# Handing the normalised input over block by block, and reordering ScalarE's work around the value product, in a two-layer hybrid decoder step

**Trace summary.** One profiled execution on the slowest core, in us unless ns is written; L12 is line 12 of the kernel. 1 busy time (PEld: TensorE's weight loads), 2 busy tenths in 40 slices (PEclk: granted clock), 3 DMA queues, 4 the chain that ended last, 5 costly groups with the idle time before them and its releaser, 6 DMA issues.

```text
span 2130.8 us, 31954 instructions
## 1 busy us (share of the span) xinstructions
PE 1996.9 (94%) x13986; PEld 1859.1 (87%) x13986; DVE 899.7 (42%) x1268; ACT 595.6 (28%) x835; POOL 672.1 (32%) x322
## 2 busy tenths in 40 slices
PE   7999998699899999999999989977999999999996
PEld 7997775599599999999999968757977999999996
DVE  5627776432424320332345567744333433113324
ACT  4114521132333221222321263212323322122221
POOL 2333012333033434333433310134320333343432
PEclk9999899799999999999999999988999999999998
DMA  5422223534322222222253222235252222222221
GB/s 189 133 90 71 92 67 137 189 140 174 124 70 80 80 81 91 87 80 86 84 182 123 80 91 79 94 129 233 80 198 90 70 90 80 80 91 88 80 84 70
DMA packets 65122, 226.55 MB, mean 106 GB/s; under 512 B 11044, under 2 KB 13768, under 8 KB 62808
## 3 DMA queue, kind: packets, MB, share of 16 engines
q1 hardware_dynamic: 64984, 224.52, 30.2%
HBM read 207.19 MB, written 13.76 MB: 104 GB/s over the span
## 4 chain that ended last, share of the span: by engine, by line
PE 89%; DVE 7%; ACT 2%; issue 1%; POOL 1%; DMA 0%; DVEq 0%; ACTq 0%; SPq 0%
PE PS L597 87%; DVE CY L1561 1%; DVE XL L1393 1%; DVE CY L1562 1%; POOL VB L274 1%; PE PS L809 1%; ACT XH L1071 1%; ACT V L1071 0%; PE PS L862 0%; DVE VB L274 0%; DVE RS L1403 0%; DVE S L1988 0%; ACT PX L1071 0%; DVE GT L1576 0%; DVE CY L1556 0%
## 5 line engine op out<-in xcount | busy, mean ns | idle before, releaser
L1035 POOL TENSOR_TENSOR WL<-RAW,WH 128x1024 fp32r<-128x1024 f32 (+1 forms) x244 | 596.8, 2446 | 1111.4 <-ACT WH L1071 1111.4
L597 PE MATMUL PS<-XH,WH 128*128 128x288 f32 x2880 | 623.0, 298 | 31.1 <-DVE XL L1393 15.8
L597 PE MATMUL PS<-XL,WH 128*128 128x288 f32 x2880 | 618.7, 296 | 0.0
L597 PE MATMUL PS<-XH,WL 128*128 128x288 f32 x2880 | 618.4, 297 | 0.0
L1071 ACT ACTIVATE WH<-RAW 128x1024 fp32r<-128x1024 f32 x244 | 258.8, 1060 | 1014.4 <-PE PS L597 1007.2
L597 PEld LDWEIGHTS PS<-XH,WH 128*128 128x128 f32 x2880 | 466.5, 190 | 36.1 <-issue 16.6
L597 PEld LDWEIGHTS PS<-XH,WL 128*128 128x128 f32 x2880 | 466.0, 189 | 0.0
L597 PEld LDWEIGHTS PS<-XL,WH 128*128 128x128 f32 x2880 | 465.9, 189 | 0.0
L597 PE MATMUL PS<-HH,WH 128*128 128x288 f32 x704 | 151.1, 296 | 3.6 <-DVE FT L2056 3.6
L597 PE MATMUL PS<-HL,WH 128*128 128x288 f32 x704 | 150.8, 296 | 0.0
L597 PE MATMUL PS<-HH,WL 128*128 128x288 f32 x704 | 150.7, 296 | 0.0
(11 more groups left out here) (249 smaller groups left out, 2198.2 us busy)
## 6 DMA issues: line engine op xcount, KB each, us to landing
RAW<-in_w_gu SPq DMA_DIRECT2D x88, 512.0 KB, 3.2
RAW<-in_w_dn SPq DMA_DIRECT2D x48, 512.0 KB, 3.2
RAW<-in_w_in SPq DMA_DIRECT2D x44, 512.0 KB, 3.5
KV<-in_cache_k SPq DMA_DIRECT2D x32, 512.0 KB, 7.2
KV<-in_cache_v SPq DMA_DIRECT2D x32, 512.0 KB, 5.0
MW<-in_w_xk SPq DMA_DIRECT2D x16, 512.0 KB, 4.2
RAW<-in_w_v SPq DMA_DIRECT2D x16, 512.0 KB, 3.3
RAW<-in_w_out SPq DMA_DIRECT2D x16, 512.0 KB, 5.5
```

Source lines behind the costliest of these rows:

```text
L597: return nc.tensor.matmul(out, lhsT=lhsT, rhs=rhs, start=start, stop=stop)
L1035: nc.gpsimd.tensor_tensor(WL[:, s, w], RAW[:, r, w], WH[:, s, w].bitcast(f32), ALU.subtract).then_inc(split_done.sem, 1)
```

**Old kernel.**

| what | value |
|---|---|
| time, median of 3 (lowest to highest) | 2133.6 us (2132.2 to 2134.27) |
| the profiled execution: its time, its span | 2132.61 us, 2130.8 us |
| PE busy | 1996.9 us, 94% of the span |
| DVE, ACT, POOL busy | 899.7 us, 595.6 us, 672.1 us |
| PE's share of the chain that ended last | 89% (DVE 7%, ACT 2%) |
| POOL's split of a weight unit, L1035 | 244 times, mean 2446 ns |
| ACT's copies to WH, L1071 | 244 times, mean 1060 ns |

**Reference program.**

```python
def rmsnorm(x, g):
    y = x * lax.rsqrt(jnp.mean(x * x, axis=-1, keepdims=True) + EPS)
    return y * g

def layer(x, ...):
    mix, new_state = mixing(rmsnorm(x, g_mix), ...)      # w_in projection, value columns among it, then w_out
    x = x + mix
    x = x + cross_attn(rmsnorm(x, g_xattn), mem_k, mem_v, w_xq, w_xo)
    x = x + swiglu(rmsnorm(x, g_ffn), w_gate, w_up, w_down)

# in mixing: log_f = log_sigmoid(fm + b_f); gates silu(gr), silu(rg), sigmoid(om); conv + silu on the mLSTM q and k
```

**Modification.** TensorE now signals (`x_read`) after each of the first seven blocks of the last unit of `out` and `xo`, and ScalarE writes each new `XH` block when its old content has been read; the split of the weight unit that used to stand among these copies comes after the last square. VectorE makes the low halves of blocks 0 to 3 before it adds the last result block, and the others after it. In the value stretch the split of unit 4 follows the third silu instead of the fourth, the first half's copies come ahead of the sigmoids instead of behind them, and the splits of units 5, 6 and 7 stand behind the second sigmoid, behind the sixth, and behind the absolute value that begins the forget gate. One memset (`ST`) no longer waits for the value product.

```diff
@@ TensorE, features() @@
                             last = three(outs, wh, wl, hi, lo, k == 0, k == KB - 1)
+                            if stage in ("out", "xo") and b == KB - 1 and k < KB - 1:
+                                last.then_inc(x_read.sem, 1)
                         last.then_inc(unit_done.sem, 1)
@@ ScalarE, next_norm() @@
                         upper(stage, k + SPLIT_SLOTS)
                         act.wait_ge(gemm_evac.sem, gemm_evac.at(l, B0[stage] + k + 1))
                         square(n, k)
-                    act.wait_ge(unit_done.sem, unit_done.at(l, U0[stage] + 8))
                     for k in range(KB - 1):
+                        act.wait_ge(x_read.sem, x_read.at(l, (KB - 1) * (n - 1) + k + 1))
                         x_upper(name, k)
-                        if k == 2:
-                            upper(stage, 7 + SPLIT_SLOTS)
                     act.wait_ge(gemm_evac.sem, gemm_evac.at(l, B0[stage] + KB))
                     x_upper(name, KB - 1)
                     square(n, KB - 1)
+                    upper(stage, 7 + SPLIT_SLOTS)
@@ ScalarE, value stretch @@
                     do(dst[:, 6 + b % 2, :], CY[:, :], ACT.Silu).then_inc(conv_out.sem, 1)
-                    if b != 2:
-                        upper("v", (2, 3, None, 4)[b])
+                    if b < 3:
+                        upper("v", 2 + b)
...
+                act.wait_ge(rtok_ready.sem, rtok_ready.at(l, 1))
+                act.wait_ge(mn_ready.sem, mn_ready.at(l, 1))
+                evacuate_v(0)
                 for p in range(PAIRS):
...
                     do(SW[:, p % 2, :], GT[:, p, :], ACT.Sigmoid).then_inc(gate_sig.sem, 1)
-                    if p == 5:
+                    if p == 1:
                         upper("v", 5)
-                act.wait_ge(rtok_ready.sem, rtok_ready.at(l, 1))
-                act.wait_ge(mn_ready.sem, mn_ready.at(l, 1))
-                evacuate_v(0)
-                upper("v", 6)
+                    elif p == 5:
+                        upper("v", 6)
 
                 act.wait_ge(f_ready.sem, f_ready.at(l, 1))
                 do(R1[:, :], FM[:, :], ACT.Abs).then_inc(act_step.sem, act_step.tick())
+                upper("v", 7)
                 act.wait_ge(act_step.sem, act_step.at(l))
                 do(R1[:, :], R1[:, :], ACT.Exp, scale=-1.0).then_inc(act_step.sem, act_step.tick())
                 act.wait_ge(act_step.sem, act_step.at(l))
                 do(R1[:, :], R1[:, :], ACT.Ln, bias=1.0).then_inc(f_exp.sem, 1)
-                upper("v", 7)
@@ VectorE, next_norm() @@
                     for b in range(KB):
...
+                        if b == KB - 1:
+                            add_square(l, sq_ready, sq_used, n, b - 1)
+                            for k in range(4):
+                                x_rest(n, name, k)
                         add_to_x(stage, b)
-                        if b >= 1:
+                        if 1 <= b < KB - 1:
                             add_square(l, sq_ready, sq_used, n, b - 1)
-                    for k in range(KB - 1):
+                    for k in range(4, KB):
                         x_rest(n, name, k)
-                    x_rest(n, name, KB - 1)
                     add_square(l, sq_ready, sq_used, n, KB - 1)
                     rms(n)
@@ VectorE, value stretch @@
+                dve.wait_ge(st_stored.sem, st_stored.at(l, 0))
+                V_.memset(ST[:, :, :], 0.0).then_inc(dve_step.sem, dve_step.tick())
                 dve.wait_ge(unit_done.sem, unit_done.at(l, U0["v"] + 8))
-                dve.wait_ge(st_stored.sem, st_stored.at(l, 0))
                 V_.memset(ROWS[0:36, :], 0.0).then_inc(dve_step.sem, dve_step.tick())
                 V_.memset(RHS[:, :, :], 0.0).then_inc(dve_step.sem, dve_step.tick())
-                V_.memset(ST[:, :, :], 0.0).then_inc(dve_step.sem, dve_step.tick())
```

More of the change, by code:

```diff
@@ L102 @@
     "xmx_ready": 4, "xexp_ready": 4, "xp_done": 4, "xpt_ready": 4, "xh2_ready": 4,
-    "xl2_ready": 4, "gu_s": 22, "gu_h": 22, "hh_ready": 22, "hl_ready": 22, "fin_ready": 9, "qz_zero": 1,  "swap_done0": 192, "swap_done1": 192,
+    "xl2_ready": 4, "x_read": 14, "gu_s": 22, "gu_h": 22, "hh_ready": 22, "hl_ready": 22, "fin_ready": 9, "qz_zero": 1,  "swap_done0": 192, "swap_done1": 192,
     "dve_step": 217, "act_step": 5, "pool_step": 18,
@@ L409, in build @@
         xl2_ready = sig("xl2_ready")
+        x_read = sig("x_read")
         gu_s = sig("gu_s")
```

**Outcome.** New time over old: 0.9905, so faster.

The changed kernel takes 2113.97 us (median of 4, 2112.61 to 2114.97) against 2133.83 us (4, 2132.2 to 2134.27): ratio 0.9905, 95% interval 0.9892 to 0.9917, so 20 us less. The profiled execution took 2112.61 us, its span is 2110.8 us.

The account below looks back on a forecast made before the run. TensorE was taken to bound both stretches, idle only where its input or a bank comes late. Handovers 15.5 us plus value product 4 us make 19.5 us off 2133.6 us: 2114 us, range 2108 to 2121 us.

Parts of the forecast that it names:

- Both waits at each of the four handovers go: Handovers behind `out` and `xo`: nearly all of TensorE's 15.8 us in eight waits for first low halves goes, counted as 15.5 us.
- Four pairs of halves are made under the last unit: Handovers: the first four pairs of high and low halves are made under the last unit, which runs some 6.4 us.
- The low halves come at 1.0 us each: Handovers: a low half takes about 1.0 us; blocks 4 to 7 come every 1.0 us against TensorE's 0.8 us a block.
- The next unit's split ends 1.5 us before it is wanted: Handovers: although placed later, the split of the next weight unit still ends some 1.5 us before TensorE wants it.
- The two waits in the value product go, a new one of 2.5 us comes before unit 5: Value product, each layer: waits of 1.7 and 2.7 us vanish, about 2.5 us arises before unit 5; some 2 us stay.
- The second copies start 2.2 us earlier, with the product's end: Value stretch: the second copies can start with the product's end, about 2.2 us earlier than 218.8 us.
- 4 us over two layers: Value stretch: total gain of 4 us over both layers, or 0 if the forget gate's chain is late.
- The slower outcome: Forget gate's chain 8 us later per layer, late handover splits costing 3 us four times beyond savings: 2140 us; slower 0.02.

**Why the prediction was right.**

The forecast was 2114 us, from 15.5 us at the handovers and 4 us around the value product; measured were 2113.97 us, and on the trace 16.8 us and 4.2 us, less 0.9 us at the two ends. The main cause is the handover of the normalised input behind `out` and `xo`: TensorE's eight waits there for the activations' low halves, 15.8 us together, are gone. With the handover alone the kernel took 2118.89 us against 2133.16 us, and with the value stretch's new order alone 2127.79 us.

- **Both waits at each of the four handovers go.** Right: 15.8 us of waits for the low halves fell to none there. The term was a little small (15.5 us, measured 16.8 us): besides the wait, the first pair of matmuls behind each idle time was slower, 0.51 us and 0.53 us instead of 0.43 us, and pairs that otherwise overlap could not.
- **Four pairs of halves are made under the last unit.** Nearly: seven high halves but only three low halves are written when that unit ends, because a sum ahead of them on VectorE took 2.57 us instead of 0.75 us beside a split by GpSimd. TensorE did not wait for it.
- **The low halves come at 1.0 us each.** Mis-sized, and this hid a cause. The 1.0 us was the mean of a group of eight, 8.04 us. Seven of them take 0.81 us, and one takes 2.7 us because GpSimd is splitting a weight unit beside it. That one made the second wait at each handover, 1.6 us. With all low halves put behind the last addition again, one of them took 2.93 us and both waits came back, 2127.83 us; with the split held back until they were written, none took over 0.815 us and the wait of 1.6 us was gone. So the change gains by two things: the first low halves are ready when the last unit ends, and GpSimd's split no longer falls among them.
- **Both engines are needed.** The prediction counted the pairs of halves without telling them apart. With the high halves early and the low halves late the kernel took 2127.83 us, no less than with the old handover (2127.79 us); with the low halves in the new order and the high halves late it took 2119.57 us, which keeps about 8 of the handover's 14 us.
- **The next unit's split ends 1.5 us before it is wanted.** Too good: it ends 0.06 us before the unit begins, in part because it now runs into the last low half and the sum behind it and takes 3.41 us instead of 2.72 us. TensorE begins that unit 1.16 us after the statistics' matmuls instead of 0.76 us, so the late split costs some 0.3 us at each handover. It did not show in the total, where the waits were worth more than reckoned.
- **The two waits in the value product go, a new one of 2.5 us comes before unit 5.** Right: 1.7 us and 2.7 us gone, 2.65 us new.
- **The second copies start 2.2 us earlier, with the product's end.** The step that failed. They started 0.6 us earlier. After the new wait TensorE ran at 1.2 GHz for about 3 us (granted clock 0.52), so that units 5 to 7, the last of the value product's eight, took 22.0 us where at the pace of before (102 matmuls in 23.45 us) 90 take 20.7 us. The forget gate's chain came later than reckoned too: four of the gate products took 4.82 us, beside a split by GpSimd from 193.73 to 196.07 us, and the exponentials ended at 218.0 us, 0.2 us before the copies began behind the product. The copy that was to fall clear of the split did, 0.45 us instead of 2.53 us. So two chains ended together, and taking the new wait away left the time as it was: with unit 5's split first, the wait was 0.27 us and the product ended 3.2 us earlier, but in the first layer the second copies began only 1.4 us earlier, behind the exponentials, and the 102 matmuls behind them took 28.3 us instead of 26.7 us, after a stretch at a granted clock of 0.62 instead of 1.00. The kernel took 2112.46 us against 2134.63 us, a ratio whose interval holds that of the change.
- **4 us over two layers.** The number came out, in part by luck. That the value stretch gains is shown: with its new order alone the kernel took 5.4 us less, between 3.6 and 7.9 us by the interval. Of the 1.8 us in the first layer of the changed kernel 0.6 us are the earlier copies; about 1.1 us came behind them, where the same 102 matmuls ran in 26.7 us instead of 27.8 us at a granted clock that was 0.82 in the mean instead of 0.76. This part is not firmly the change's: with the handover alone, the value code untouched, the first scores began 0.7 us later than before in the first layer, and the second layer's value stretch took 1.5 us longer. Another 1.0 us came in the mixing behind, which the prediction did not name and no run explains.
- **The slower outcome**, a forget gate 8 us late and splits that make TensorE wait 3 us at each handover, did not come: the gate's exponentials ended 3.5 us later than before, and the splits cost 0.3 us at each handover.

**What to carry to other kernels.**

Where a product reuses the buffers that the product before it has just read, signal each block as it is read and let every engine that writes into them begin then; one engine that still waits for the end can take the whole gain (VectorE did; with only ScalarE waiting, 8 of 14 us stayed). A group's mean in a profile can hide one slow member: look at shortest, median and longest, and at what the neighbouring engine does then. Before a wait is taken away, check which other chain ends at the same place, since the second one limits what the removal is worth.

**What the runs showed of the hardware.**

**VectorE and GpSimd stop each other.** A sum of 0.75 us took 2.57 us beside a split by GpSimd of 2.48 us, a low half of 0.81 us took 2.7 us beside one of 2.72 us, and where the low halves came first it was the split that grew, to 3.41 us. The Trainium skill, page "SBUF — State Buffer", section "Who interferes with whom", says that the pair of ports which the two engines share is an exclusive lock, that a VectorE instruction with two SBUF inputs contends with a GpSimd instruction that reads SBUF, and that the order of issue decides which of the two blocks. The traces agree: each of these instructions has two such inputs, and the slow sum began 0.53 us after the split (459.16 and 458.63 us) and ended 0.62 us after it.

**The clock need not fall after the same wait.** TensorE waited 2.67 us in the middle of unit 4 in the kernel before and in that with the handover alone. In the first it ran on at 2.4 GHz (granted clock 1.00 in the 3 us behind the wait), in the second it fell to 1.2 GHz (0.50). From 194 to 206 us the granted clock (third value from the end) was 1.00 before and 0.86 with the handover alone:

```profile
194.00:206.00 12.00, 10.67 (x47) 8.84 (x48) 5.01 (x6) 9.43 (x13) 3.80 (x2) 1.00 0.28 89
```

```profile
194.00:206.00 12.00, 10.48 (x40) 8.56 (x41) 3.63 (x5) 8.87 (x12) 3.99 (x2) 0.86 0.23 79
```

The product's last 102 matmuls took 23.45 us and 24.86 us. At the end of the program the wait is the same too: 3.37 us stand before the last statistics in the kernel before and in the changed one, and the four matmuls behind it took 1.44 us before (granted clock 0.79) and 2.26 us after (0.50):

```profile
2115.35 1.44 PE L597 MATMUL PS<-RS,ONES 128*128 128x288 f32 x4 [3.37 <-DVE RS L1403]
```

```profile
2094.51 2.26 PE L598 MATMUL PS<-RS,ONES 128*128 128x288 f32 x4 [3.37 <-DVE RS L1406]
```

The Trainium skill, page "TensorE: Matmul & The Clock Gate", section "What's actually happening", says that the same kernel has different numbers of slow matmuls at its start from run to run. The traces agree in kind: behind the same wait in the same code, seven matmuls were slow in one kernel and none in the other, in one trace of each. Differences of about 1 us behind such waits, in single traces, are thus not to be read as an effect of the code.
